# Pairs of weight chunks in one 2 MB transfer, and x added at the end of the output projection

## The chip, the cores and the metric

The kernel runs on one Trainium2 chip, as one program on 8 cores. Each core has its own TensorE (PE, products), VectorE (DVE), ScalarE (ACT), GpSimd (POOL), SyncE (SP, which here issues all transfers), 16 DMA engines and an on-chip memory of 128 partitions. The metric is the device time in microseconds of the slowest core.

## The reference

One layer of a hybrid decoder on 256 tokens of width 2048, all in float32:

```
xn = rms_norm(x)
q_a, k_a, v_a, o_a, if, q_b, k_b, v_b, gates = split(xn @ w_in)
h_a = rms_norm(mlstm(q_a, k_a, v_a, if)) * sigmoid(o_a)        # 4 heads
h_b = causal_attention(rms_norm(q_b), rms_norm(k_b), v_b)      # 8 heads, ALiBi
merged = sigmoid(g_A) * (h_a @ w_branch_a) + sigmoid(g_B) * (h_b @ w_branch_b)
x = x + merged @ w_out
x = x + relu(rms_norm(x) @ w_up)^2 @ w_down
```

The weights are large (w_up and w_down alone have 2 x 2048 x 8192 values) and the tokens few.

## The kernel before

The tokens are cut into 4 groups of 64, and two cores share a group: each makes one half of the output columns. Nothing is exchanged between cores, so every core reads nearly all weights itself, 220 MB.

**The stream.** The host packs the weights, in the order in which they are needed, into chunks of [128 rows, 2048 values], 1 MB with rows of 8 KB, one row for each partition. There are 208 chunks, the first 96 in `w_front` (input projection and the two branches), the rest in `w_back` (output projection `out`, 16 chunks; `up`, 64; `down`, 32). They land in a ring of 14 slots in the on-chip memory. SyncE (L259 to 270) walks over the chunks in order: from the fifteenth on it waits until TensorE has counted up `used` for the chunk that held the slot before (L264), then issues one transfer (L267) that counts up the slot's semaphore `landed`. The last chunk comes in two halves (L269, L270). One transfer is spread over the 16 DMA engines.

**The products.** TensorE takes the chunks in the same order. `own_rows` (L718) waits for a chunk (`chunk`, L713), multiplies (L732) and counts up `used`. `all_rows` does the same for three stages in which ScalarE and VectorE first split the weights into two parts. Everything else stands between these stages on TensorE's queue: transposes (`turn`, L764), attention scores, weighted sums.

**Around the output projection.** VectorE merges the branches in two halves of 512 columns (L687 to 691), TensorE turns each half (`turn_merged`), ScalarE keeps it in `mT` (L469). The 16 `out` chunks give two halves of x2, 8 chunks each, in the banks 0 and 1. The old x is added by TensorE itself: `begin_with_x(n)` (L971 to 977) starts the sum of half n with four products of the identity with x, which lies in two parts, `xn_hi` and `xn_lo`. `xn_lo` has the same addresses as `x_rows`, and `xn_hi` the same as `late`. VectorE copies a finished half to `x2` (L694), ScalarE squares it (L473), TensorE turns it (`turn_x2`), VectorE keeps it in `x2T` (L696), and the `up` products read it. In both kernels the order on each engine is as written in the code.

Of the kernel before, what the change touches and what calls it, by code (L numbers as in the profile page):

```python
# [25 lines left out]
P = 128  # L26
S, D, FF = 256, 2048, 8192
M = S // P
T = 64
# [3 lines left out]
N = 512  # L33
# [19 lines left out]
NN = D // BLOCK  # L53
# [3 lines left out]
CHUNK = 2048  # L57
TAIL = CHUNK // 2
RING = 14
# [4 lines left out]
FIRST, _at = {}, 0  # L64
# [2 lines left out]
    _at += _n  # L67
N_CHUNKS = _at
N_FRONT = FIRST["out"]
END = {name: FIRST[name] + n for name, n in SIZES}  # L70
SPLIT = {"kb0": 0, "kb1": KT, "ka": 2 * KT}
SPLIT_SLOTS = 4
# [10 lines left out]
F32 = mybir.dt.float32  # L83
# [6 lines left out]
def build_program():  # L90
    nc = bass.Bass("TRN2", target_bir_lowering=False)
    x_in = nc.dram_tensor("x_rows_in", [4, P, M, N], F32, kind="ExternalInput").ap()
    small_in = nc.dram_tensor("small_in", [P, N_SMALL], F32, kind="ExternalInput").ap()
    w_front = nc.dram_tensor("w_front", [N_FRONT, P, CHUNK], F32, kind="ExternalInput").ap()
    w_back = nc.dram_tensor("w_back", [N_CHUNKS - N_FRONT, P, CHUNK], F32, kind="ExternalInput").ap()
    out = nc.dram_tensor("out_part", [P, N], F32, kind="ExternalOutput").ap()

    with ExitStack() as ctx:
# [3 lines left out]
        def sem(name):  # L102
            return ctx.enter_context(nc.semaphore(name))
# [14 lines left out]
        xn_hi = shared("xn_hi", [P, M * D], F32R)  # L118
        late = sb("late", [P, KT * S])
# [43 lines left out]
        h_unread = part(early, 1536, N)  # L163

        x2 = part(x_rows, 0, NN * N, n=NN)
        x2T = part(x_rows, 1024, NN * N, n=NN, c=4)
        mT = part(x_rows, 2048, NN * N, n=NN, c=4)
        hbT = part(x_rows, 3072, N, c=4)
        haT = part(x_rows, 3584, N, c=4)
# [14 lines left out]
        ident = sb("ident", [P, P])  # L184
# [30 lines left out]
        pos_widened, pos_spread = sem("pos_widened"), sem("pos_spread")  # L215
        used = sem("used")
        zeros_made, w_if_zeroed, w_if_made = sem("zeros_made"), sem("w_if_zeroed"), sem("w_if_made")
        ident_made, own_made, masks_made = sem("ident_made"), sem("own_made"), sem("masks_made")
# [36 lines left out]
        @block.sync  # L255
        def _(sp):
            sp.dma_start(small[:, :], small_in).then_inc(small_landed, 16)
            x4 = x_rows[:, :].rearrange("p (m q n) -> p m q n", m=M, q=4)
            for c in range(N_CHUNKS):  # L259
                if c < 4:  # L260

                    sp.dma_start(x4[:, :, c, :], x_in[c]).then_inc(x_landed[c], 16)
                if c >= RING:
                    sp.wait_ge(used, c - RING + 1)  # L264
                src = w_front[c] if c < N_FRONT else w_back[c - N_FRONT]
                if c < N_CHUNKS - 1:
                    sp.dma_start(ring[:, c % RING, :], src).then_inc(landed[c % RING], 16)  # L267
                else:
                    sp.dma_start(ring[:, c % RING, 0:TAIL], src[:, 0:TAIL]).then_inc(landed[c % RING], 16)  # L269
                    sp.dma_start(ring[:, c % RING, TAIL:CHUNK], src[:, TAIL:CHUNK]).then_inc(tail_landed, 16)  # L270
            sp.wait_ge(out_made, 1)
            sp.dma_start(out, o_rows).then_inc(stored, 16)
            sp.wait_ge(stored, 16)
# [41 lines left out]
        def _(act):  # L315
# [30 lines left out]
            def split_weights(stage, first, last):  # L346

                for k in range(first, last):
                    n = SPLIT[stage] + k
                    c = FIRST[stage] + k // 4  # L350
                    if k % 4 == 0:
                        act.wait_ge(landed[c % RING], 16 * (c // RING) + 16)
# [66 lines left out]
            for m in range(M):  # L419
                last = act.activation(ka_rows[:, m, :], ps[:, 4 + m, :], ACT.Copy, scale=rstd[:, m:m + 1])  # L420
# [10 lines left out]
            for m in range(M):  # L431
                a = D * m
# [49 lines left out]
        def _(dve):  # L482
# [139 lines left out]
            for m in range(M):  # L622
                dve.wait_ge(xn_hi_made, m + 1)
                a = D * m
# [65 lines left out]
                dve.wait_ge(b_gated, n + 1)  # L690
                dve.tensor_tensor(g, g, gates[:, NN + n, :], ALU.add).then_inc(merged, 1)
            for n in range(NN):
                dve.wait_ge(used, FIRST["out"] + 8 * n + 8)
                dve.tensor_copy(x2[:, n, :], ps[:, n, :]).then_inc(x2_made, 1)  # L694
                dve.wait_ge(x2_turned, n + 1)
                scale_turned(x2T[:, n, :, :], 6 + n, "g_mlp", 8 * n).then_inc(x2T_kept, 1)  # L696
# [15 lines left out]
        def _(pe):  # L712
            def chunk(c):  # L713

                pe.wait_ge(landed[c % RING], 16 * (c // RING) + 16)
                return ring[:, c % RING, :]

            def own_rows(c0, chunks, tiles, width, feat, dst, first=0, last=None, ready=None, begun=False):  # L718


                k_end = chunks * tiles
                for i in range(first, chunks if last is None else last):
                    w = chunk(c0 + i)
                    for t in range(tiles):
                        k = tiles * i + t
                        if c0 + i == N_CHUNKS - 1 and t > 0:
                            pe.wait_ge(tail_landed, 16)
                        if ready is not None:
                            ready(k)
                        for h in range(HALVES):  # L730
                            a = (HALVES * t + h) * width
                            done = pe.matmul(dst(h), feat(k, h), w[:, a:a + width], start=k == 0 and not begun, stop=k == k_end - 1)  # L732
                    done.then_inc(used, 1)

            def all_rows(stage, bank, first=0, last=KT):
# [14 lines left out]
            def half_of(bank, a=0, n=N):  # L750
                return lambda h: ps[T * h:T * h + T, bank, a:a + n]
# [216 lines left out]

            m_feat, x2_feat, up_feat = tile_of_blocks(mT), tile_of_blocks(x2T), tile_of_blocks(upT)

            def begin_with_x(n):  # L971

                for h in range(HALVES):
                    a = BLOCK * n + N * h
                    dst = half_of(n)(h)
                    pe.matmul(dst, ident[:, 0:T], xn_hi[:, a:a + N].bitcast(F32), start=True, stop=False)
                    pe.matmul(dst, ident[:, 0:T], xn_lo[:, a:a + N].bitcast(F32), start=False, stop=False)
# [12 lines left out]
            turn_x2(1)  # L990
# [33 lines left out]
    return w.reshape(k // (P * tiles), tiles, P, n).transpose(0, 2, 1, 3).reshape(-1, P, tiles * n)  # L1024


def front_stream(w_in, w_a, w_b):
# [18 lines left out]
    return np.concatenate(parts, axis=0)  # L1046


def back_stream(w_out, w_up, w_down, half):
    order = [(n + half) % NN for n in range(NN)]  # L1050
    up = np.concatenate([w_up[BLOCK * n:BLOCK * n + BLOCK] for n in order], axis=0)
    parts = [packed(w_out[:, BLOCK * n:BLOCK * n + BLOCK], 2) for n in order]
    parts += [packed(up[:, BLOCK * b:BLOCK * b + BLOCK], 2) for b in range(N_UP)]
    parts.append(packed(w_down[:, BLOCK * half:BLOCK * half + BLOCK], 2))
    return np.concatenate(parts, axis=0)


# [38 lines left out]
```

## Time and profile before

| | us |
|---|---|
| runs shown | 668.92, 671.6, 671.98 (median 671.6) |
| the profiled execution | 668.39 |
| its span, slowest core (all: 662.1 to 666.8) | 666.8 |
| TensorE busy (76%) | 508.9 |
| VectorE busy (14%) | 94.2 |
| ScalarE busy (14%) | 90.2 |
| queue of the weight transfers, share of 16 DMA engines | 97.6% |

The span runs from the first to the last instruction of the slowest core. A share of 16 engines near 100% means that every DMA engine has a packet under way all the time, not that a packet could go no faster. Busy time of TensorE counts matmuls from their start to a modelled end. In the lists of transfers, "SPq" is the queue of SyncE.

### The profile page before, as it was taken

The page shows a single profiled execution, that of the slowest core. Times are in us where ns is not written, and L with a number is a line of the kernel's source. Part 1 is how long each engine was busy: PE and PEld are TensorE (multiplying, and loading weights), DVE is VectorE, ACT ScalarE, POOL GpSimd, SP SyncE. Part 2 cuts the span into 40 slices and gives each one's busy share as a digit, 9 for nine tenths or more (in the row PEclk, how much of TensorE's full clock was granted, in tenths as well). Part 3 has the DMA queues.
Part 4 walks back from the last instruction along what each step waited for, and adds up shares of the span by engine and source line. Part 5 has one row for each costly group of instructions (what it writes and reads, how often), then busy time and mean ns, then how long its engine had stood idle before and what let it go on. Part 6 is the DMA issues. An engine that isn't in the chain of part 4 may idle for free.

```text
span 666.8 us, 6941 instructions; the slowest of 8 cores (662.1 to 666.8 us)
## 1 busy us (share of the span) xinstructions
PE 508.9 (76%) x2706; PEld 245.6 (37%) x2706; DVE 94.2 (14%) x180; ACT 90.2 (14%) x193; POOL 8.9 (1%) x22
## 2 busy tenths in 40 slices
PE   6999999997989889576866666657766656655665
PEld 5755847633929466122312222212212212211111
DVE  4814314440201010001000000000000000000000
ACT  2645426250202011000000000000000000000000
POOL 0010010000000000000000000000000000000000
PEclk9999999999999999999999999998999999999999
DMA  8999999999999999999999999999999999999993
GB/s 244 336 335 338 339 330 335 346 343 346 328 334 334 347 343 344 321 343 343 344 346 328 343 335 343 346 323 341 347 349 342 331 337 348 344 337 343 330 351 123
DMA packets 31503, 221.01 MB, mean 331 GB/s; under 512 B 3440, under 2 KB 3568, under 8 KB 4976
## 3 DMA queue, kind: packets, MB, share of 16 engines
q1 hardware_dynamic: 31472, 220.57, 97.6%
q8 instruction: 22, 0.36, 0.2%
q14 instruction: 9, 0.07, 0.0%
HBM read 220.30 MB, written 0.26 MB: 331 GB/s over the span
## 4 chain that ended last, share of the span: by engine, by line
SPq 51%; PE 25%; DMA 20%; issue 2%; ACT 1%; DVE 1%; DVEq 0%; ACTq 0%
SPq L267 51%; DMA ring<-w_back 10%; PE ps L732 10%; DMA ring<-w_front 9%; PE ps L743 3%; PE ps L746 3%; PE ps L747 3%; PE ps L900 1%; PE ps L901 1%; PE ps L902 1%; PE ps L764 1%; DMA x_rows<-x_rows_in 1%; PE ps L812 1%; ACT xh L362 0%; SPq L264 0%
## 5 line engine op out<-in xcount | busy, mean ns | idle before, releaser
L732 PE MATMUL ps<-ring,x_rows 128*64 128x512 f32 x768 | 187.0, 606 | 100.9 <-DMA ring<-w_back 79.9
L732 PEld LDWEIGHTS ps<-ring,x_rows 128*64 128x64 f32 x768 | 55.8, 137 | 223.2 <-issue 223.2
L732 PE MATMUL ps<-ring,y 128*64 128x128 f32 (+2 forms) x640 | 90.2, 426 | 36.1 <-DMA ring<-w_back 36.1
L732 PE MATMUL ps<-ring,xT_own 128*64 128x512 f32 (+1 forms) x448 | 93.2, 565 | 11.4 <-DMA ring<-w_front 11.4
L732 PEld LDWEIGHTS ps<-ring,y 128*64 128x64 f32 x640 | 41.3, 136 | 83.8 <-issue 79.1
L732 PEld LDWEIGHTS ps<-ring,xT_own 128*64 128x64 f32 x448 | 31.7, 137 | 68.5 <-issue 66.1
L743 PE MATMUL ps<-w_parts,xh 128*128 128x512 f32 x96 | 39.0, 406 | 3.5 <-DVE w_parts L497 3.3
L747 PE MATMUL ps<-w_parts,xl 128*128 128x512 f32 x96 | 38.4, 400 | 0.0
L746 PE MATMUL ps<-w_parts,xh 128*128 128x512 f32 x96 | 38.4, 400 | 0.0
L497 DVE TENSOR_TENSOR w_parts<-ring,w_parts 128x512 fp32r<-128x512 f32 x48 | 31.8, 688 | 27.7 <-ACT w_parts L356 27.6
L356 ACT ACTIVATE w_parts<-ring 128x512 fp32r<-128x512 f32 x48 | 28.7, 630 | 27.9 <-PE ps L747 17.3
L479 ACT ACTIVATE late<-ps,x_r 128x512 f32<-128x512 f32 x8 | 5.5, 687 | 193.6 <-PE ps L732 169.4
L743 PEld LDWEIGHTS ps<-w_parts,xh 128*128 128x128 f32 x96 | 18.6, 193 | 8.0 <-issue 4.3
L747 PEld LDWEIGHTS ps<-w_parts,xl 128*128 128x128 f32 x96 | 18.6, 194 | 4.1
L746 PEld LDWEIGHTS ps<-w_parts,xh 128*128 128x128 f32 x96 | 18.6, 194 | 3.6
L707 DVE COPY y<-ps 128x512 f32<-128x512 f32 x8 | 5.5, 692 | 91.5 <-PE ps L764 91.5
L900 PE MATMUL ps<-pT_hi,xn_hi 128*128 128x256 f32 x64 | 18.3, 286 | 0.0
L901 PE MATMUL ps<-pT_lo,xn_hi 128*128 128x256 f32 x64 | 18.1, 283 | 0.0
L902 PE MATMUL ps<-pT_hi,xn_lo 128*128 128x256 f32 x64 | 18.1, 283 | 0.0
L705 DVE TENSOR_TENSOR late<-late 128x512 f32<-128x512 f32 x8 | 5.5, 692 | 87.0 <-ACT late L479 87.0
L655 DVE TENSOR_TENSOR y<-ps,small 128x512 f32<-128x512 f32 x12 | 8.3, 692 | 67.0 <-PE ps L902 67.0
L341 ACT ACTIVATE y<-ps,small 128x256 f32<-128x256 f32 x24 | 10.1, 472 | 22.0 <-PE ps L902 22.0
(156 smaller groups left out, 258.9 us busy)
## 6 DMA issues: line engine op xcount, KB each, us to landing
ring<-w_back SPq DMA_DIRECT2D x111, 1024.0 KB, 33.8
ring<-w_front SPq DMA_DIRECT2D x96, 1024.0 KB, 33.1
x_rows<-x_rows_in SPq DMA_DIRECT2D x4, 512.0 KB, 10.7
ring<-w_back SPq DMA_DIRECT2D x2, 512.0 KB, 29.9
out_part<-early SPq DMA_DIRECT2D x1, 256.0 KB, 2.1
small<-small_in SPq DMA_DIRECT2D x1, 92.5 KB, 2.0
```

The source lines that it names most:

```text
L267: sp.dma_start(ring[:, c % RING, :], src).then_inc(landed[c % RING], 16)
L341: last = act.activation(y[:, 2 * g + t, :, :], ps[:, Y_BANKS[g % 4], S * t:S * t + S].rearrange("p (j c) -> p j c", j=2), ACT.Copy, scale= ...
L356: act.activation(w_parts[:, 0, n % SPLIT_SLOTS, :], ring[:, c % RING, a:a + N], ACT.Copy).then_inc(hi_made, 1)
L497: dve.tensor_tensor(w_parts[:, 1, n % SPLIT_SLOTS, :], ring[:, (FIRST[stage] + k // 4) % RING, a:a + N], w_parts[:, 0, n % SPLIT_SLOTS, :] ...
L655: dve.tensor_tensor(y[:, 2 * g:2 * g + 2, :, :].rearrange("p t j c -> p t (j c)"), ps[:, Y_BANKS[g % 4], :].rearrange("p (t c) -> p t c", ...
L732: done = pe.matmul(dst(h), feat(k, h), w[:, a:a + width], start=k == 0 and not begun, stop=k == k_end - 1)
L743: done = pe.matmul(ps[:, bank + m, :], xh[:, k, tokens], w_hi, start=k == 0, stop=False)
L746: pe.matmul(ps[:, bank + m, :], xh[:, k, tokens], w_lo, start=False, stop=False)
L747: done = pe.matmul(ps[:, bank + m, :], xl[:, k, tokens], w_hi, start=False, stop=k == KT - 1)
L900: pe.matmul(y_sum, xn_hi[:, a:a + P], weights_hi(m), start=m == 0, stop=False)
L901: pe.matmul(y_sum, xn_hi[:, a:a + P], weights_lo(m), start=False, stop=False)
L902: last = pe.matmul(y_sum, xn_lo[:, a:a + P], weights_hi(m), start=False, stop=m == M - 1)
```

## The change

`cut_into_units` joins two neighbouring chunks whose slots are neighbours in the ring, 0 and 1, 2 and 3 and so on. The first 4 and the last 10 chunks stay alone; 97 pairs and 14 single chunks are left. The host lays out a pair as [128 rows, 4096 values], so a row is 16 KB and fills two slots of one partition. SyncE issues one transfer for a pair once both of its slots are free, and it counts up one semaphore, that of the first slot; whoever reads either chunk waits for that.

`begin_with_x` becomes `end_with_x`: the four products with the identity come after the 8 chunks of their half, and count up a new semaphore `x_added`, on which VectorE's copy to `x2` now waits. Since `xn_lo` is thereby read for longer, `x2T` moves from `x_rows` to an unused part of `late`.

```diff
+LAP = (2,) * 7
+HEAD, SINGLE, LAST = 4, N_CHUNKS - 10, (N_FRONT, N_CHUNKS - 2, N_CHUNKS - 1)
+def cut_into_units():
+    first, size = [], {}
+    c = 0
+    while c < N_CHUNKS:
+        slot, at = c % RING, 0
+        for n in LAP:
+            if at <= slot < at + n:
+                break
+            at += n
+        n = at + n - slot
+        if c < HEAD or c >= SINGLE:
+            n = 1
+        for end in LAST:
+            if c + n > end > c:
+                n = end - c
+        first.append(c)
+        size[c] = n
+        c += n
+    return first, size
+UNITS, UNIT_SIZE = cut_into_units()
+UNIT_OF = {c: u for u in UNITS for c in range(u, u + UNIT_SIZE[u])}
+def landings(c):
+    return sum(1 for u in UNITS if u <= UNIT_OF[c] and u % RING == UNIT_OF[c] % RING)
...
-        x2T = part(x_rows, 1024, NN * N, n=NN, c=4)
+        x2T = part(late, 2048, NN * N, n=NN, c=4)
...
-                if c >= RING:
-                    sp.wait_ge(used, c - RING + 1)
-                src = w_front[c] if c < N_FRONT else w_back[c - N_FRONT]
-                if c < N_CHUNKS - 1:
-                    sp.dma_start(ring[:, c % RING, :], src).then_inc(landed[c % RING], 16)
-                else:
+                if c in UNIT_SIZE:
+                    n = UNIT_SIZE[c]
+                    if c + n > RING:
+                        sp.wait_ge(used, c + n - RING)
+                    w, at = (w_front, c) if c < N_FRONT else (w_back, c - N_FRONT)
+                    src = w[P * CHUNK * at:P * CHUNK * (at + n)].rearrange("(p n) -> p n", p=P)
+                    if c < N_CHUNKS - 1:
+                        sp.dma_start(ring[:, c % RING:c % RING + n, :].rearrange("p s n -> p (s n)"),
+                                     src).then_inc(landed[c % RING], 16)
+                if c == N_CHUNKS - 1:
...
-                pe.wait_ge(landed[c % RING], 16 * (c // RING) + 16)
+                pe.wait_ge(landed[UNIT_OF[c] % RING], 16 * landings(c))
...
-                dve.wait_ge(used, FIRST["out"] + 8 * n + 8)
+                dve.wait_ge(x_added, n + 1)
                 dve.tensor_copy(x2[:, n, :], ps[:, n, :]).then_inc(x2_made, 1)
...
-            begin_with_x(0)
             turn_merged(0)
-            own_rows(FIRST["out"], 8, 2, N, m_feat, half_of(0), last=4, begun=True)
-            begin_with_x(1)
+            own_rows(FIRST["out"], 8, 2, N, m_feat, half_of(0), last=4)
             turn_merged(1)
-            own_rows(FIRST["out"], 8, 2, N, m_feat, half_of(0), first=4)
-            own_rows(FIRST["out"] + 8, 8, 2, N, m_feat, half_of(1), last=4, begun=True)
+            own_rows(FIRST["out"], 8, 2, N, m_feat, half_of(0), first=4, more=True)
+            end_with_x(0)
+            own_rows(FIRST["out"] + 8, 8, 2, N, m_feat, half_of(1), last=4)
             turn_x2(0)
-            own_rows(FIRST["out"] + 8, 8, 2, N, m_feat, half_of(1), first=4)
+            own_rows(FIRST["out"] + 8, 8, 2, N, m_feat, half_of(1), first=4, more=True)
+            end_with_x(1)
```

On SyncE's queue, after the transfers of x and the first chunks, there stood before (a chunk is 128x2048, half of one 128x1024):

```order
L267 DMA ring<-w_front 128x2048 x93
L267 DMA ring<-w_back 128x2048 x111
L269 DMA ring<-w_back 128x1024
L270 DMA ring<-w_back 128x1024
L272 DMA out_part<-early 128x512
```

and now:

```order
L306 DMA ring<-w_front 128x2048
L306 DMA ring<-w_front 128x4096 x46
L306 DMA ring<-w_back 128x4096 x51
L306 DMA ring<-w_back 128x2048 x9
L309 DMA ring<-w_back 128x1024
L310 DMA ring<-w_back 128x1024
L312 DMA out_part<-early 128x512
```

46 and 51 transfers of a pair stand where 92 and 102 of a chunk stood; the order of the data is the same.

On TensorE's queue at the output projection there stood before (L732 is `own_rows`, L764 a transpose, L976 and L977 the products that add x):

```order
L976 MATMUL ps<-xn_hi,ident 64x512
L977 MATMUL ps<-xn_lo,ident 64x512
L976 MATMUL ps<-xn_hi,ident 64x512
L977 MATMUL ps<-xn_lo,ident 64x512
L764 MATMUL ps<-ident,gates 128x128 x4
L732 MATMUL ps<-ring,x_rows 64x512 x16
L976 MATMUL ps<-xn_hi,ident 64x512
L977 MATMUL ps<-xn_lo,ident 64x512
L976 MATMUL ps<-xn_hi,ident 64x512
L977 MATMUL ps<-xn_lo,ident 64x512
L764 MATMUL ps<-ident,gates 128x128 x4
```

and now (L772, L804, L1016 and L1017 are the same lines in the new file):

```order
L804 MATMUL ps<-ident,gates 128x128 x4
L772 MATMUL ps<-ring,x_rows 64x512 x16
L804 MATMUL ps<-ident,gates 128x128 x4
L772 MATMUL ps<-ring,x_rows 64x512 x16
L1016 MATMUL ps<-xn_hi,ident 64x512
L1017 MATMUL ps<-xn_lo,ident 64x512
L1016 MATMUL ps<-xn_hi,ident 64x512
L1017 MATMUL ps<-xn_lo,ident 64x512
L772 MATMUL ps<-ring,x_rows 64x512 x16
L804 MATMUL ps<-ident,x_rows 128x128 x4
```

The four products that add x to the first half stood ahead of the first transposes of the merged branches; they now stand after the half's last chunk and ahead of the second half's first. Those of the second half moved in the same way, behind its last chunk.

## Rows read from the trace of the kernel before

**Rows 1.** The page, span in 40 slices: DMA engines, busy tenths, and GB/s.

```profile
DMA  8999999999999999999999999999999999999993
GB/s 244 336 335 338 339 330 335 346 343 346 328 334 334 347 343 344 321 343 343 344 346 328 343 335 343 346 323 341 347 349 342 331 337 348 344 337 343 330 351 123
```

**Rows 2.** Stretches: length, busy PE, PEld, DVE, ACT, POOL, PEclk, DMA share, GB/s.

```profile
20.00:140.00 120.00, 119.25 (x653) 77.17 (x653) 48.48 (x93) 55.98 (x124) 6.57 (x11) 1.00 1.00 338
140.00:280.00 140.00, 123.03 (x948) 78.05 (x946) 16.54 (x26) 19.01 (x41) 0.89 (x2) 1.00 1.00 338
280.00:640.00 360.00, 236.16 (x998) 74.11 (x994) 18.10 (x28) 8.14 (x14) 0.74 (x2) 1.00 1.00 340
```

**Rows 3.** Waits of TensorE and of SyncE's queue: us in total, times, longest.

```profile
PE ps L732 <- DMA ring<-w_back: 116.0, 103, 2.0
...
SPq L264 <- PE ps L732: 49.2, 28, 6.3
...
SPq L264 <- PE ps L743: 26.6, 8, 5.1
```

**Rows 4.** Chain that ended last, in order of time: start, us, what.

```profile
133.44 28.74 DMA ring<-w_front
...
628.01 31.74 DMA ring<-w_back
...
659.88 3.67 PE ps L732 x16
```

**Rows 5.** The page: queues (packets, MB, share), transfers (KB each, us to landing).

```profile
q1 hardware_dynamic: 31472, 220.57, 97.6%
q8 instruction: 22, 0.36, 0.2%
...
ring<-w_back SPq DMA_DIRECT2D x111, 1024.0 KB, 33.8
```

**Rows 6.** DMA packets and main queue from 280 to 640 us.

```profile
DMA packets 16803, 122.47 MB, mean 340 GB/s; under 512 B 1863, under 2 KB 1863, under 8 KB 1863
...
q1 hardware_dynamic: 16790, 122.29, 99.6%
```

**Rows 7.** DMA in 658.46:658.51, 659.54:659.59, 659.38:659.43, and 659.403:661.893.

```profile
q1 hardware_dynamic: 1, 0.01, 38.6%
...
q1 hardware_dynamic: 1, 0.00, 19.9%
...
q1 hardware_dynamic: 2, 0.00, 21.0%
...
q1 hardware_dynamic: 17, 0.07, 6.4%
```

**Rows 8.** Stretches near the end, columns as in the second group.

```profile
650.00:652.00 2.00, 0.94 (x6) 0.40 (x6) 0.00 (x0) 0.00 (x0) 0.00 (x0) 1.00 1.01 340
652.00:654.00 2.00, 1.07 (x6) 0.17 (x2) 0.00 (x0) 0.00 (x0) 0.00 (x0) 1.00 0.84 287
654.00:656.00 2.00, 1.01 (x6) 0.53 (x8) 0.00 (x0) 0.00 (x0) 0.00 (x0) 1.00 0.46 176
```

**Rows 9.** DMA packets and main queue from 650.5 to 652.5 us.

```profile
DMA packets 127, 0.65 MB, mean 324 GB/s; under 512 B 16, under 2 KB 16, under 8 KB 80
...
q1 hardware_dynamic: 127, 0.65, 99.9%
```

**Rows 10.** Timeline of TensorE and of VectorE: start, us, what, idle before.

```profile
315.82 1.08 PE L976 MATMUL ps<-xn_hi,ident 128*64 128x512 f32 x4
...
317.69 0.66 PE L764 MATMUL ps<-ident,gates 128*128 128x128 f32 x4
...
327.49 1.08 PE L976 MATMUL ps<-xn_hi,ident 128*64 128x512 f32 x4
...
341.41 1.94 PE L732 MATMUL ps<-ring,x_rows 128*64 128x512 f32 x8 [1.41 <-DMA ring<-w_back]
...
316.99 0.69 DVE L691 TENSOR_TENSOR gates<-gates 128x512 f32<-128x512 f32 x1 [0.17 <-DVE gates L689]
```

More of the change, by code:

```diff
@@ L93, in build_program @@
     small_in = nc.dram_tensor("small_in", [P, N_SMALL], F32, kind="ExternalInput").ap()
-    w_front = nc.dram_tensor("w_front", [N_FRONT, P, CHUNK], F32, kind="ExternalInput").ap()
-    w_back = nc.dram_tensor("w_back", [N_CHUNKS - N_FRONT, P, CHUNK], F32, kind="ExternalInput").ap()
+    w_front = nc.dram_tensor("w_front", [N_FRONT * P * CHUNK], F32, kind="ExternalInput").ap()
+    w_back = nc.dram_tensor("w_back", [(N_CHUNKS - N_FRONT) * P * CHUNK], F32, kind="ExternalInput").ap()
     out = nc.dram_tensor("out_part", [P, N], F32, kind="ExternalOutput").ap()
@@ L215, in build_program @@
         pos_widened, pos_spread = sem("pos_widened"), sem("pos_spread")
+        x_added = sem("x_added")
         used = sem("used")
@@ L351, in split_weights @@
                     if k % 4 == 0:
-                        act.wait_ge(landed[c % RING], 16 * (c // RING) + 16)
+                        act.wait_ge(landed[UNIT_OF[c] % RING], 16 * landings(c))
                     if n >= SPLIT_SLOTS:
@@ L713, in chunk, with own_rows @@
             def chunk(c):
-                pe.wait_ge(landed[c % RING], 16 * (c // RING) + 16)
+                pe.wait_ge(landed[UNIT_OF[c] % RING], 16 * landings(c))
                 return ring[:, c % RING, :]
-            def own_rows(c0, chunks, tiles, width, feat, dst, first=0, last=None, ready=None, begun=False):
+            def own_rows(c0, chunks, tiles, width, feat, dst, first=0, last=None, ready=None, more=False):
                 k_end = chunks * tiles
@@ L731, in own_rows @@
                             a = (HALVES * t + h) * width
-                            done = pe.matmul(dst(h), feat(k, h), w[:, a:a + width], start=k == 0 and not begun, stop=k == k_end - 1)
+                            done = pe.matmul(dst(h), feat(k, h), w[:, a:a + width], start=k == 0, stop=k == k_end - 1 and not more)
                     done.then_inc(used, 1)
@@ L969, in _, with end_with_x @@
             m_feat, x2_feat, up_feat = tile_of_blocks(mT), tile_of_blocks(x2T), tile_of_blocks(upT)
-            def begin_with_x(n):
+            def end_with_x(n):
                 for h in range(HALVES):
@@ L975, in begin_with_x @@
                     dst = half_of(n)(h)
-                    pe.matmul(dst, ident[:, 0:T], xn_hi[:, a:a + N].bitcast(F32), start=True, stop=False)
-                    pe.matmul(dst, ident[:, 0:T], xn_lo[:, a:a + N].bitcast(F32), start=False, stop=False)
-            begin_with_x(0)
+                    pe.matmul(dst, ident[:, 0:T], xn_hi[:, a:a + N].bitcast(F32), start=False, stop=False)
+                    last = pe.matmul(dst, ident[:, 0:T], xn_lo[:, a:a + N].bitcast(F32), start=False, stop=True)
+                last.then_inc(x_added, 1)
             turn_merged(0)
-            own_rows(FIRST["out"], 8, 2, N, m_feat, half_of(0), last=4, begun=True)
-            begin_with_x(1)
+            own_rows(FIRST["out"], 8, 2, N, m_feat, half_of(0), last=4)
             turn_merged(1)
-            own_rows(FIRST["out"], 8, 2, N, m_feat, half_of(0), first=4)
-            own_rows(FIRST["out"] + 8, 8, 2, N, m_feat, half_of(1), last=4, begun=True)
+            own_rows(FIRST["out"], 8, 2, N, m_feat, half_of(0), first=4, more=True)
+            end_with_x(0)
+            own_rows(FIRST["out"] + 8, 8, 2, N, m_feat, half_of(1), last=4)
             turn_x2(0)
-            own_rows(FIRST["out"] + 8, 8, 2, N, m_feat, half_of(1), first=4)
+            own_rows(FIRST["out"] + 8, 8, 2, N, m_feat, half_of(1), first=4, more=True)
+            end_with_x(1)
             pe.wait_ge(x2T_kept, 1)
@@ L1024, in packed, with in_units @@
     return w.reshape(k // (P * tiles), tiles, P, n).transpose(0, 2, 1, 3).reshape(-1, P, tiles * n)
+def in_units(chunks, at):
+    return np.concatenate([chunks[u - at:u - at + UNIT_SIZE[u]].transpose(1, 0, 2).reshape(-1) for u in UNITS
+                           if at <= u < at + len(chunks)])
 def front_stream(w_in, w_a, w_b):
@@ L1045, in front_stream @@
     parts += [packed(w[:, BLOCK * n:BLOCK * n + BLOCK], 2) for w in (w_b, w_a) for n in range(NN)]
-    return np.concatenate(parts, axis=0)
+    return in_units(np.concatenate(parts, axis=0), 0)
 def back_stream(w_out, w_up, w_down, half):
@@ L1054, in back_stream @@
     parts.append(packed(w_down[:, BLOCK * half:BLOCK * half + BLOCK], 2))
-    return np.concatenate(parts, axis=0)
+    return in_units(np.concatenate(parts, axis=0), N_FRONT)
 def kernel(x, norm_mix, w_in, b_if, norm_h_mlstm, norm_q_moba, norm_k_moba, w_branch_a, w_branch_b, w_out, norm_mlp, w_up,
```

## The prediction

> **What bounds the kernel now.** I read the slices of the span first. The row of the DMA engines stands at 9 tenths or more from the second slice to the last but one, and the GB/s under it stay between 321 and 351 [rows 1]. The table of three stretches sets TensorE beside it: 338, 338 and 340 GB/s at a DMA share of 1.00, with TensorE busy 119.25 of 120 us in the first and 236.16 of 360 us in the third [rows 2]. So the rate of the weight stream does not care what the computing engines do. Then the waits: TensorE waited 103 times for a chunk of w_back, 116.0 us in all, and SyncE waited 49.2 and 26.6 us for ring slots that TensorE had not yet freed [rows 3]. Do the waits of SyncE starve the stream? The chain of waits has one of them: the transfer issued at 133.44 us, the moment its slot came free, needed 28.74 us to land [rows 4]. A megabyte takes 1.049 MB / 340 GB/s = 3.1 us, so some nine transfers stood in the queue ahead of it. The median of 33.8 us from issue to landing [rows 5] says about eleven in the second half. The queue is never empty; the kernel ends when the stream ends. The end of the chain confirms it: the last whole chunk lands at 628.01 + 31.74 = 659.75 us, and 3.67 us of products follow [rows 4]. What counts is therefore how long the 16 DMA engines need for 220.57 MB.
>
> **What one row costs a DMA engine.** The queue's row gives 31472 packets [rows 5]: 128 rows per transfer, and 16 small packets per transfer that report its end, one per engine. So each engine carries 8 rows and one small packet of every transfer. From 280 to 640 us there are 16790 packets on the queue, 1863 of them small, at 99.6% of 16 engines [rows 6]: 0.996 x 16 x 360 = 5737 us, less 1863 x 9 ns for the small ones (their price follows), over 14927 rows: 383 ns for 8 KB. At the very end, when one engine is left, single rows can be timed, each alone in a stretch of 50 ns: 38.6% of 16 engines is 309 ns for 8 KB, 19.9% is 159 ns for 4 KB, and the stretch with a small packet besides shows 1.1% more, 9 ns [rows 7]. Twice 159 less 309 leaves 9 ns that a row costs whatever its length. These records overlap: 16 rows of 4 KB and a small packet would make 16 x 159 + 9 = 2553 ns, and started within 2490 ns [rows 7], 3.7 ns less for each. So a packet's fixed cost is 5.5 ns of the engine's time by the overlap, 9 ns without it. The other 74 ns of the 383 are waiting, since the same row took 309 ns alone: 19% of the stream's time is contention for the memory.
>
> **Part 1, pairs in one transfer.** Of 208 chunks, 194 come as 97 pairs. A pair saves each engine 8 rows and one small packet, 9 packets. 97 x 9 x 5.5 ns = 4.8 us; with 9 ns, 7.9 us. All 16 engines save it side by side, so it is time of the stream.
> How much of it gets through the contention? The tail shows how the rate goes with the engines' demand: share 1.01 gives 340 GB/s, 0.84 gives 287, 0.46 gives 176 [rows 8]. From 0.46 to 1.01 the rate rises by 164 per 0.55, that is 298 per unit against 340 in proportion: 0.88. The memory is contended, but a little more demand still brings nearly as much more data. (The other cores fade at about the same time, so the reading is for all together, which is what the change does too.) With 0.88 the saving is 4.2 to 6.9 us; I take the middle, 5.5 us. The ends of this term are 0, if the rate is a hard limit, and 7.9 us.
>
> **Part 2, do longer rows wait differently?** No row of the trace shows a 16 KB row of this queue. The nearest is the stretch from 650.5 to 652.5 us, with 64 rows of 4 KB among 47 of 8 KB and 16 small packets at 99.9% [rows 9]: 32.0 us less 0.1, less 47 x 383 ns, leaves 216 ns per 4 KB row, 57 ns of waiting where half of 74 would be 37. So a short row waited 20 ns more than its bytes explain. Carried over to rows of 8 KB, halving their number would save 97 x 8 x 20 ns = 15.5 us. Those rows are half rows with a gap behind each, unlike whole chunks, and there are few, so I take 1 us; the end above is 0.88 x 15.5 = 13.6 us of gain. The end below is a loss: if waiting grew by a tenth per byte, 97 x 16 x 7.4 ns = 11.5 us.
>
> **Part 3, coarser landings.** The first half of a pair is usable about 3.1 us later, and its slot is asked for only when the second slot of the pair is free too. In the stretch that waits for data TensorE has 1.94 us of work per chunk and then idles, 1.41 us at 341.41 [rows 10], 116.0 / 103 = 1.1 us on average [rows 3]; it will do two chunks, then idle for twice that. While it works 4 us on one pair, six other pairs, some 37 us of stream, are queued. Early on the slack is nine transfers against a delay of about two chunks. I cost this at nothing; without that cover it would be up to 3.1 us once. The first 4 and last 10 chunks land as before, so start and tail stay.
>
> **Part 4, adding x at the end.** begin_with_x(0) starts at 315.82 us, and the transposes behind it at 317.69, 1.87 us later. VectorE's last merging step ends at 316.99 + 0.69 = 317.68 us, so TensorE had to wait until then anyway. The second one starts at 327.49 [rows 10]. After the move each follows the last chunk of its half: x2 comes 1.87 us later, VectorE's copy and ScalarE's square behind it too. The transposes of x2 are four chunks further on TensorE's queue, over 8 us of products, so they find it ready. TensorE makes up the 1.87 us from the idle time between chunks. Cost nothing; if uncovered, 2 x 1.87 = 3.7 us. The new place of x2T takes nothing away: both of its regions are free by then. SyncE issues some hundred transfers fewer, which nobody waited for.
>
> **The sum.** 5.5 + 1.0 = 6.5 us gained. The profiled execution took 668.4 us with a span of 666.8, the runs shown 668.92, 671.6 and 671.98; the median lies 3.2 above the profiled one. From the profiled time it would be 661.9, from the median 665.1. I give all times against the mean of the four, 670.2: forecast **663.7 us**.
>
> **The rivals.**
> *No change, 670.2 us.* The memory is a hard limit for the cores together, and what an engine saves per row it waits longer. For it: 338 to 340 GB/s in every stretch [rows 2]. Against it: the tail's 0.88 [rows 8]. The same time comes out if the hardware cuts rows into 8 KB pieces; then only 97 x 9 ns are saved. Against that, the instruction queue moves 22 packets with 0.36 MB, 16 KB each [rows 5].
> The Trainium skill, HBM Reference, section Specifications, gives a core about 358 GB/s when both cores of a pair stream. By that, 340 is already 95% of what can be had, and this rival is the likely one; the trace agrees with the size, not with a flat top in its tail. The skill's DMA: Bandwidth & Descriptors, section iDMA fabric, reports about 702 GB/s for two cores that stream with rows of only 4 KB, 351 each: by that, short rows are not what holds this kernel at 340. No run here shows that.
> *Slower, 676 us.* A 16 KB row keeps an engine on one place of the memory for over 600 ns, so engines that meet there hinder each other longer. The point from which it decides: 4.8 us / (97 x 16 half rows) = 3.1 ns more waiting per 8 KB, 4% of the 74, eats the gain; 10% costs 11.5 - 4.8 = 6.7 us, times 0.88 about 6 us. For it: nothing in the trace tells how the wait goes above 8 KB. Against it: the 4 KB rows waited more per byte, not less [rows 9].
> *Much faster, about 651 us.* The 20 ns per row of part 2 hold for whole rows as well: 5.5 + 13.6 = 19 us. Against it: few rows, another layout.
>
> **How the numbers follow.** Chances: forecast (2 to 10 us gained, in the main over 0.5%) 0.43, much faster 0.13, no change 0.27, slower 0.17. A difference of 0.5%, 3.35 us, is about what can be told from no change here. That makes faster 0.56, same 0.27, slower 0.17. The range reaches down past the full fixed cost and half of part 2 (670.2 - 7.9 - 6.8 = 655.5, I put 654) and up over no change in a slow draw to half of the loss (673).
>
> **What would show it.** The queue's packets fall by 97 x 144 to 17504. Right: the time per 16 KB row in the middle stretch is below 2 x 383 by 10 to 15 ns, GB/s there rise from 340 to about 343, TensorE's waits for w_back halve in number and not in sum. No change: the row takes 766 ns. Slower: above that, GB/s under 338. Starved: DMA share under 0.98 somewhere before 640 us. Wrong in part 4: TensorE waits on VectorE or ScalarE in the up stage. I am wrong above all if waiting does not go by bytes.

## The result, and the profile after

| | before | after |
|---|---|---|
| median of 8 runs each, us | 672.38 | 668.34 |
| lowest to highest, us | 668.92 to 673.18 | 664.09 to 672.03 |
| ratio after / before, 95% interval | | 0.9931 [0.9907, 0.9956] |
| the profiled execution, us | 668.39 | 668.59 |
| its span, slowest core, us | 666.8 | 667.0 |

The change made the kernel faster by 0.7%: 0.0069 x 672.4 = 4.6 us by the ratio, 4.0 us by the medians. The forecast was 663.7 us, a gain of 6.5 against the mean of four runs. The two profiled executions are no measure of it: that of before lies below all eight of its runs, that of after just above its median. So the profile is read for rates and counts, the gain from the ratio.

The page of the kernel after: DMA engines in busy tenths and GB/s over 40 slices, the main queue (packets, MB, share), the transfers (KB each, us to landing).

```profile
DMA  7999999999999999999999999999999999999993
GB/s 231 315 339 332 337 335 336 344 337 334 338 341 334 343 342 341 342 346 336 345 343 343 337 344 337 346 337 345 335 346 342 341 340 346 341 345 343 334 340 120
...
q1 hardware_dynamic: 17504, 220.57, 97.7%
...
ring<-w_back SPq DMA_DIRECT2D x51, 2048.0 KB, 39.1
ring<-w_front SPq DMA_DIRECT2D x46, 2048.0 KB, 34.7
```

31472 packets [rows 5] have become 17504 with the same bytes: 97 x 144 less. 39.1 us from issue to landing in w_back, at 3.1 us for each MB, are between twelve and thirteen chunks in flight, so the ring of 14 is nearly full there; in w_front 34.7 us are eleven. That is the cover that the prediction's part 3 counted on. The stream still has no hole [rows 1].

The same kernel, the three stretches, and behind them the 2 us at the end (columns as in [rows 2]).

```profile
20.00:140.00 120.00, 115.15 (x626) 76.78 (x626) 45.13 (x91) 51.18 (x117) 6.55 (x11) 0.99 1.00 335
140.00:280.00 140.00, 127.11 (x960) 80.56 (x956) 19.89 (x28) 24.56 (x51) 0.89 (x2) 0.98 1.00 340
280.00:640.00 360.00, 248.21 (x1008) 86.93 (x1009) 18.79 (x29) 8.14 (x14) 0.74 (x2) 0.93 1.00 342
...
650.00:652.00 2.00, 0.62 (x4) 0.00 (x0) 0.00 (x0) 0.00 (x0) 0.00 (x0) 1.00 1.00 303
652.00:654.00 2.00, 1.22 (x6) 0.57 (x8) 0.00 (x0) 0.00 (x0) 0.00 (x0) 1.00 0.77 274
654.00:656.00 2.00, 1.48 (x8) 0.40 (x6) 0.00 (x0) 0.00 (x0) 0.00 (x0) 1.00 0.49 201
```

338, 338 and 340 GB/s [rows 2] have become 335, 340 and 342. The gain is in the later stages; in the first 140 us this execution is behind.

Packets and the main queue of the kernel after from 280 to 640 us, and the only packet of its core that started in the 50 ns from 301.04 us, a row of 16 KB.

```profile
DMA packets 8806, 122.96 MB, mean 342 GB/s; under 512 B 977, under 2 KB 977, under 8 KB 977
...
q1 hardware_dynamic: 8795, 122.80, 99.8%
...
q1 hardware_dynamic: 1, 0.02, 76.4%
```

The stretch at 301.04 us shows a row of 16 KB still as one packet: 0.764 x 16 x 50 ns = 611 ns, where 8 KB took 309 when one engine was left [rows 7]. So rows are not cut into 8 KB pieces. In the stream, 0.998 x 16 x 360 us less 977 x 9 ns are 5740 us over 122.80 MB, or 14990 times 8 KB: 383 ns, as before. The queue carried 122.80 MB here against 122.29 [rows 6], 0.42% more: 0.2% is share (99.8 against 99.6%), 0.14% the time of 886 fewer small packets, (1863 - 977) x 9 ns of 5760 us, and the time per byte gave next to nothing in this execution.

Waits of TensorE and of SyncE's queue, in the kernel after.

```profile
PE ps L772 <- DMA ring<-w_back: 104.0, 55, 3.2
...
PE ps L772 <- ACT x_rows L509: 0.9, 1, 0.9
...
SPq L302 <- PE ps L772: 492.6, 94, 15.8
SPq L302 <- PE ps L783: 72.4, 6, 14.9
```

TensorE waits half as often and 1.7 times as long each time, 104.0 us in 55 waits against 116.0 in 103 [rows 3]. SyncE's waits for ring slots rise from 49.2 and 26.6 us to 492.6 and 72.4, which looks alarming and is not: the DMA share beside them is 1.00.

The prediction did not reckon with one thing: between 280 and 640 us the granted clock of TensorE, which now works on two chunks without a break, was 0.93 in this execution and 1.00 before, and TensorE was busy 248.21 us instead of 236.16 [rows 2]. These 12 us came out of its waiting, 116.0 to 104.0, so they cost nothing here, but leave less of it.

The end of the chain of waits of the kernel after (start, us, what).

```profile
628.62 31.43 DMA ring<-w_back
660.19 3.67 PE ps L772 x16
663.95 0.69 DVE early L749
```

The kernel ends as before [rows 4]: the last whole chunk lands, 3.67 us of products follow.

The timeline of TensorE and of VectorE around the added x (start, us, what, idle before).

```profile
343.54 3.65 PE L772 MATMUL ps<-ring,x_rows 128*64 128x512 f32 x16 [1.97 <-DMA ring<-w_back]
346.99 1.08 PE L1016 MATMUL ps<-xn_hi,ident 128*64 128x512 f32 x4
...
349.93 3.65 PE L772 MATMUL ps<-ring,x_rows 128*64 128x512 f32 x16 [1.00 <-DMA ring<-w_back]
...
356.36 3.65 PE L772 MATMUL ps<-ring,x_rows 128*64 128x512 f32 x16 [2.78 <-DMA ring<-w_back]
...
349.04 0.69 DVE L734 COPY x_rows<-ps 128x512 f32<-128x512 f32 x1 [24.68 <-PE ps L1017]
```

x is added right behind the half's last chunk, VectorE copies at 349.04, and TensorE still waits for the next pair: 1.00 us before 349.93, 2.78 us before 356.36 where it stood at 1.97 us before the addition. The addition filled waiting time.

### The profile page after: what moved, and what is told of

It reads as the page before. It is cut to its first block, busy times and chain, and to the rows that moved or that the text cites. A ratio compares the mean times of both kernels' runs of the same rounds, so it can differ in the third digit from the quotient of the medians.

```text
span 667.0 us, 6752 instructions; the slowest of 8 cores (659.9 to 667.0 us)
## 1 busy us (share of the span) xinstructions
PE 521.5 (78%) x2706; PEld 260.4 (39%) x2706; DVE 94.2 (14%) x180; ACT 90.4 (14%) x193; POOL 8.9 (1%) x22
## 3 DMA queue, kind: packets, MB, share of 16 engines
q1 hardware_dynamic: 17504, 220.57, 97.7%
## 4 chain that ended last, share of the span: by engine, by line
DMA 72%; PE 24%; SPq 3%; issue 1%; DVE 0%; ACT 0%; ACTq 0%; DVEq 0%
DMA ring<-w_back 46%; DMA ring<-w_front 26%; PE ps L772 13%; SPq L306 3%; PE ps L783 2%; PE ps L786 2%; PE ps L787 2%; PE ps L940 1%; PE ps L941 1%; PE ps L942 1%; PE ps L804 0%; SPq L298 0%; PE ps L907 0%; DVE w_parts L537 0%; ACT w_parts L396 0%
## 5 line engine op out<-in xcount | busy, mean ns | idle before, releaser
L772 PE MATMUL ps<-ring,late 128*64 128x512 f32 x512 | 130.3, 654 | 59.1 <-DMA ring<-w_back 59.0
L772 PE MATMUL ps<-ring,y 128*64 128x128 f32 (+2 forms) x640 | 91.0, 436 | 31.1 <-DMA ring<-w_back 31.1
L772 PE MATMUL ps<-ring,xT_own 128*64 128x512 f32 (+1 forms) x448 | 95.2, 579 | 11.0 <-DMA ring<-w_front 11.0
L772 PEld LDWEIGHTS ps<-ring,late 128*64 128x64 f32 x512 | 43.3, 149 | 139.8 <-issue 139.8
L772 PE MATMUL ps<-ring,x_rows 128*64 128x512 f32 x256 | 65.0, 653 | 30.0 <-DMA ring<-w_front 15.2
L772 PEld LDWEIGHTS ps<-ring,y 128*64 128x64 f32 x640 | 43.8, 139 | 77.1 <-issue 72.3
L772 PEld LDWEIGHTS ps<-ring,xT_own 128*64 128x64 f32 x448 | 33.3, 140 | 68.5 <-issue 66.1
L772 PEld LDWEIGHTS ps<-ring,x_rows 128*64 128x64 f32 x256 | 22.1, 148 | 70.0 <-issue 70.0
## 6 DMA issues: line engine op xcount, KB each, us to landing
ring<-w_back SPq DMA_DIRECT2D x51, 2048.0 KB, 39.1
ring<-w_front SPq DMA_DIRECT2D x46, 2048.0 KB, 34.7
```

## Experiments

Three batches ran on three chips, on which the kernel before took 679.33, 669.32 and 669.24 us. So each ratio is against the kernel before on the same chip. The edits are against the kernel after where nothing else is said. In the expectations, theory A is the prediction's: what counts is the number of packets that a DMA engine works off. Theory B says that the size of a transfer counts (fewer, larger ones), not that of its rows. E and F concern four chunks in one transfer and are told there.

### Which part of the change brings the gain?

**x_end_only**: the addition of x at the end, but no pairs.

```diff
-LAP = (2,) * 7
+LAP = (1,) * 14
```

> Only the second half of the change: x is added at the end, every chunk is a transfer of its own as before (31472 packets). The prediction's part 4 costs this at nothing: ratio to before 1.000, within 0.3%. If adding x at the end were what brought the 0.7%, the ratio would be 0.993 here.

Measured: 680.18 us, 1.0017 [0.9994, 1.0040]. No effect that can be told.

**pairs_only**: the pairs, with x added first as before.

```diff
-        x2T = part(late, 2048, NN * N, n=NN, c=4)
+        x2T = part(x_rows, 1024, NN * N, n=NN, c=4)
...
-                dve.wait_ge(x_added, n + 1)
+                dve.wait_ge(used, FIRST["out"] + 8 * n + 8)
...
+            begin_with_x(0)
             turn_merged(0)
-            own_rows(FIRST["out"], 8, 2, N, m_feat, half_of(0), last=4)
+            own_rows(FIRST["out"], 8, 2, N, m_feat, half_of(0), last=4, begun=True)
+            begin_with_x(1)
...
```

> Only the first half of the change: pairs with 16 KB rows, x added at the start as before (17504 packets). If the pairs are the whole gain: ratio 0.993, 4 us below before. If they need the later addition of x to pay: 0.997 to 1.000. A middle stretch with 383 ns per 8 KB, as in the changed kernel, and fewer packets.

Measured: 673.73 us, 0.9922 [0.9901, 0.9943]. The pairs are the whole gain, 5.3 us on this chip.

**pairs_cut**: 2 MB transfers with rows of 16 KB in the source, but the two slots of a pair lie apart in the ring, so that each row goes as two packets of 8 KB.

```diff
+def at_slot(c):
+    return c % RING % 2 * (RING // 2) + c % RING // 2
...
+                    if n == 2:
+                        place = ring[:, :, :].rearrange("p (h s) n -> p h s n", h=2)[:, :, c % RING // 2, :]
+                        sp.dma_start(place, src.rearrange("p (h n) -> p h n", h=2)).then_inc(landed[c % RING], 16)
...
-                return ring[:, c % RING, :]
+                return ring[:, at_slot(c), :]
...
```

> As the changed kernel, 2 MB transfers from 16 KB source rows, but the two halves of a pair stand apart in the ring, so each row goes as two packets of 8 KB (29920 packets). Theory A, the number of row packets counts (the prediction's fixed cost per row): nearly nothing is left of the gain, ratio 0.999. Theory B, the size of the transfer and the order of the memory counts, not the row: the gain stays, ratio 0.993.

Measured: 679.53 us, 1.0001 [0.9985, 1.0017]. Half as many transfers, the same landings, the same layout in the source as the kernel after, and the gain is gone. Theory B falls. The 97 small packets per engine that it still saves would be worth some 0.6 us by A, less than the interval shows.

Packets and the main queue from 280 to 640 us, of x_end_only:

```profile
DMA packets 16577, 120.81 MB, mean 336 GB/s; under 512 B 1839, under 2 KB 1839, under 8 KB 1839
...
q1 hardware_dynamic: 16565, 120.64, 99.6%
```

of pairs_only:

```profile
DMA packets 8650, 122.33 MB, mean 340 GB/s; under 512 B 961, under 2 KB 961, under 8 KB 961
...
q1 hardware_dynamic: 8638, 122.16, 99.7%
```

and of pairs_cut:

```profile
DMA packets 15644, 120.62 MB, mean 335 GB/s; under 512 B 928, under 2 KB 928, under 8 KB 928
...
q1 hardware_dynamic: 15633, 120.47, 99.8%
```

336, 340 and 335 GB/s follow the packets. By the sum used above, 8 KB took 388.4, 384.5 and 390.3 ns, so on this chip the 16 KB row is 7.8 ns below two of 8 KB.

**pairs_in_two**, meant as another test of B: a pair as two transfers of 1 MB with rows of 16 KB, each of 64 partitions.

```diff
-    return sum(1 for u in UNITS if u <= UNIT_OF[c] and u % RING == UNIT_OF[c] % RING)
+    return sum(UNIT_SIZE[u] for u in UNITS if u <= UNIT_OF[c] and u % RING == UNIT_OF[c] % RING)
...
-                        sp.dma_start(ring[:, c % RING:c % RING + n, :].rearrange("p s n -> p (s n)"),
-                                     src).then_inc(landed[c % RING], 16)
+                        place = ring[:, c % RING:c % RING + n, :].rearrange("p s n -> p (s n)")
+                        for r in range(0, P, P // n):
+                            sp.dma_start(place[r:r + P // n, :], src[r:r + P // n, :]).then_inc(landed[c % RING], 16)
```

> As the changed kernel, 16 KB rows, but a pair goes as two transfers of 1 MB, 64 partitions each (19056 packets). Theory A (rows count): the gain stays but for 97 x 5.5 ns, ratio 0.993 to 0.994. Theory B (size of the transfer counts): back to before, ratio 0.999.

Measured: 891.1 to 988.7 us, median 950.8. The fastest is 1.31 times the time before, the slowest 1.46 times, which no theory had. Its page, GB/s in 40 slices, and its stretch from 100 to 300 us (columns as in [rows 2]), and core 6 from 600 to 700 us:

```profile
GB/s 250 227 217 214 219 217 217 218 218 220 222 219 217 219 221 225 224 228 226 230 242 249 245 238 243 238 233 237 237 243 251 282 313 327 349 325 358 345 294 246
```

```profile
100.00:300.00 200.00, 142.00 (x728) 80.34 (x728) 31.51 (x54) 36.39 (x74) 2.03 (x3) 0.85 1.01 218
...
600.00:700.00 100.00, 69.02 (x310) 25.07 (x312) 6.23 (x9) 2.75 (x4) 0.00 (x0) 1.00 1.01 379
```

218 GB/s with all engines occupied: in this stretch transfers of one half of the partitions, first one and then the other, went at less than two thirds of the rate. The Trainium skill, SBUF — State Buffer, section "Door 1: The DMA port swizzle", says that the rate depends on how many of 16 ports the partitions reach, and that partitions 0 to 63 reach eight; half of its 436 GB/s would be an estimate of 218, and the trace agrees with 214 to 222 from the third slice to the fifteenth. But in the same execution the same kind of transfers later went at 313 to 358 GB/s on this core (slices 33 to 38) and at 379 on core 6, where all eight cores were still at work. So it is no fixed bound on a queue of such transfers; what it hangs on besides was not tried. The run says nothing on A against B; pairs_odd_even below takes its place.

### What does a packet cost?

**rows_4k**, against the kernel before: each row of 8 KB goes as two packets of 4 KB, as the two halves of a slot lie apart. 207 chunks x 8 rows are 1656 more packets for each engine; transfers, landings and waits stay.

```diff
...
-        ring = sb("ring", [P, RING, CHUNK])
+        ring = sb("ring", [P, 2, RING, TAIL])
...
-                    sp.dma_start(ring[:, c % RING, :], src).then_inc(landed[c % RING], 16)
+                    sp.dma_start(ring[:, :, c % RING, :], src.rearrange("p (h n) -> p h n", h=2)).then_inc(landed[c % RING], 16)
...
```

> The kernel before with every 8 KB row cut into two packets of 4 KB (the ring holds the two halves of a chunk apart); transfers and the order in the memory are as before. 1656 packets more per engine. Theory A (every packet costs the stream some 5.7 ns, as the pairs alone gave: 0.0075 x 679 us / 873 packets per engine): 9.4 us more, ratio 1.014. Theory C (the memory's rate is a hard limit and only the pairs' fewer places in it helped): 1.000.

Measured: 679.87 us, 1.0163 [1.0143, 1.0184], 10.9 us: 6.6 ns for each packet. Packets and queue from 280 to 640 us:

```profile
DMA packets 30922, 119.32 MB, mean 331 GB/s; under 512 B 1822, under 2 KB 1822, under 8 KB 30910
...
q1 hardware_dynamic: 30910, 119.15, 100.0%
```

331 GB/s at a share of 1.00, where the kernel before had 340 on another chip [rows 6]. Going down from 8 KB costs what going up brings, packet for packet, though nothing lands in coarser units here.

**dummies**: behind each of 76 pairs a transfer of 8 bytes per partition from `small` into unused memory, which nobody reads. They are 684 packets more for each engine and hardly a byte.

```diff
...
+                if c >= END["ka"] + RING and UNIT_SIZE.get(c) == 2:
+                    i = 2 * (pads % 256)
+                    pads += 1
+                    sp.dma_start(spare[:, i:i + 2], small[:, 0:2]).then_inc(padded, 16)
...
```

> The changed kernel, and behind each of 76 pairs (from the stage after ka on) one more transfer of 8 bytes per partition from one place of the on-chip memory to another, which nobody reads: 684 packets more per engine that don't touch the big memory. Theory A (a packet's fixed time in the engine is what counts): 684 x 5.7 ns = 3.9 us back, ratio to before 0.998 to 0.999. Theory D (what counts is the start of a row in the big memory): the gain stays, 0.992 to 0.993.

Measured: 673.82 us, 1.0055 [1.0036, 1.0075]. Against the kernel after, 0.9931 or 0.9905 on two other chips, that is 0.0124 to 0.0150 of 669.3, 8.3 to 10.0 us or 12 to 15 ns for each packet: twice the price of a row's packet. Its transfers on the page, and the queue from 280 to 640 us:

```profile
oa<-small SPq DMA_DIRECT2D x76, 1.0 KB, 28.0
```

```profile
q1 hardware_dynamic: 16763, 121.53, 99.9%
```

The direction is A's: packets cost the stream time even where they take nothing from the large memory. Why such a packet costs twice as much stays open, and with it whether all of a row's price is the engine's own time.

### Does it go on, with longer rows or otherwise?

**quads**: four chunks in a transfer where the ring allows it, rows of 32 KB, 11312 packets.

```diff
-LAP = (2,) * 7
+LAP = (4, 4, 4, 2)
```

> As the changed kernel, with units of 4, 4, 4 and 2 chunks per lap of the ring: 32 KB rows in 4 MB transfers (11312 packets, 387 fewer per engine than with pairs). Theory A: 2.2 us less than with pairs, ratio to before 0.989 to 0.990. If coarser landings begin to cost: above 0.993, with a DMA share under 1.00 in some stretch.

Measured: 668.78 us, 1.0004 [0.9985, 1.0022]. 387 packets fewer for each engine than the kernel after should have given some 2.2 us more, at 5.7 ns each; instead the gain is lost. In its chain of waits TensorE works without a break to the end:

```profile
638.49 24.92 PE ps L772 x96
```

Two theories: the loss comes at the end, where TensorE has large units left when the stream stops (E), or everywhere, as rows over 16 KB wait longer (F).

**quads_late_pairs**: the quads up to chunk 139, pairs after it, single chunks at the end as in the kernel after.

```diff
-        for n in LAP:
+        for n in LAP if c >= 140 else (4, 4, 4, 2):
```

> Units of 4 chunks up to chunk 139, pairs up to chunk 197, single chunks at the end. Theory E (quads lost their gain at the end, where TensorE worked 24.9 us without a break behind landings of 4 MB): the gain of the pairs and of 261 packets fewer per engine, 0.990 to 0.991. Theory F (rows over 16 KB cost the stream more waiting everywhere): 0.996 to 1.000.

Measured: 669.51 us, 1.0009 [0.9988, 1.0031]. With the kernel after's end it is as slow as the quads, so the end alone doesn't explain the loss: E falls as the whole cause. The stretch from 140 to 280 us on core 5 of quads_late_pairs, on core 5 of the kernel after run on the same chip (after_again, below), and on core 0 of quads_late_pairs:

```profile
140.00:280.00 140.00, 139.87 (x946) 88.29 (x946) 22.09 (x32) 25.39 (x50) 0.00 (x0) 0.85 0.99 326
```

```profile
140.00:280.00 140.00, 139.87 (x962) 87.22 (x960) 22.08 (x32) 23.92 (x48) 0.00 (x0) 0.86 1.00 341
```

```profile
140.00:280.00 140.00, 131.40 (x990) 82.89 (x990) 22.08 (x32) 26.23 (x54) 0.19 (x1) 0.96 1.00 341
```

326 against 341 GB/s on core 5, the slowest of its run. But cores 0 to 3 of the same run had 338 to 341 with the same 32 KB rows, at a granted clock of 0.96; the low rates, 326 to 336, stand on cores 4 to 7, where the clock was 0.85 to 0.86 and TensorE busy throughout. So F doesn't hold as it was written. Nor is the clock enough by itself: in after_again, cores 2 to 5 had 0.85 to 0.86 too, and 340 to 343 GB/s. That slots come free four at a time while TensorE is behind would fit both; it was not tried. In the quads themselves the rates lie nearer together, 334 to 337 GB/s on all cores from 20 to 140 us against 339 and 340 in pairs_odd_even (below) on the same chip, so there the cause stays open.

**pairs_odd_even**: a pair as two transfers of 1 MB, of its even and its odd partitions, rows of 16 KB. 19056 packets, 97 small ones per engine more than the kernel after.

```diff
-    return sum(1 for u in UNITS if u <= UNIT_OF[c] and u % RING == UNIT_OF[c] % RING)
+    return sum(UNIT_SIZE[u] for u in UNITS if u <= UNIT_OF[c] and u % RING == UNIT_OF[c] % RING)
...
-                        sp.dma_start(ring[:, c % RING:c % RING + n, :].rearrange("p s n -> p (s n)"),
-                                     src).then_inc(landed[c % RING], 16)
+                        place = ring[:, c % RING:c % RING + n, :].rearrange("p s n -> p (s n)")
+                        for r in range(n):
+                            sp.dma_start(place[r:P:n, :], src[r:P:n, :]).then_inc(landed[c % RING], 16)
```

> 16 KB rows in transfers of 1 MB again, but a pair's two transfers take the even and the odd partitions, so each covers the whole height of the on-chip memory (19056 packets). If covering only half of the partitions was what slowed the version in two halves to 951 us: the loss is gone and the ratio to before is 0.993 to 0.994 (theory A, rows count) or 0.999 (size of the transfer counts). If the slow thing is 64 partitions per transfer as such: above 1.2 again.

Measured: 662.29 us, 0.9899 [0.9882, 0.9916]. Transfers of 1 MB keep the whole gain, the second count against B; and what slowed pairs_in_two was which partitions a transfer covers, not that there were 64.

**after_again** is the kernel after, unchanged, beside **pairs_odd_even_2**, which is pairs_odd_even again, on one chip.

> The changed kernel once more, on the same chip as the three runs beside it, so that these can be set against it. Ratio to before 0.993, as it was.

> The version with even and odd partitions in two transfers again, beside the changed kernel. If its 0.990 was real: 0.990 here, 2 us below the changed kernel. If it was the chip: the two agree within 0.2%.

Measured: after_again 663.84 us, 0.9905 [0.9886, 0.9924], a gain of 6.4 us; pairs_odd_even_2 661.11 us, 0.9878 [0.9857, 0.9899], 8.2 us. Packets and queue from 280 to 640 us, of after_again:

```profile
DMA packets 8960, 123.71 MB, mean 344 GB/s; under 512 B 994, under 2 KB 994, under 8 KB 994
...
q1 hardware_dynamic: 8949, 123.56, 99.8%
```

and of pairs_odd_even_2:

```profile
DMA packets 9913, 124.12 MB, mean 345 GB/s; under 512 B 1893, under 2 KB 1893, under 8 KB 1893
...
q1 hardware_dynamic: 9901, 123.94, 99.7%
```

8 KB take 380.5 and 378.4 ns. Twice below the kernel after (0.9899 and 0.9878 against 0.9931 and 0.9905), pairs_odd_even has the lowest times of this study. Its lead over the kernel after on the same chip, 2.7 us, is not clear of the intervals, which overlap.

**chunks_odd_even**: the same order without longer rows, that is single chunks of 8 KB rows in two transfers. 207 small packets more per engine than before.

```diff
-LAP = (2,) * 7
+LAP = (1,) * 14
...
+                        for r in range(2):
+                            sp.dma_start(ring[r:P:2, c % RING, :], src[r:P:2, :]).then_inc(landed[c % RING], 16)
...
```

> Single chunks with 8 KB rows as before, each in two transfers of its even and its odd partitions; x is added at the end. 207 packets more per engine, so 1.2 us more by the price of a packet: ratio 1.002. If the order of even and odd rows in itself makes the memory wait less, as the 0.3% between that version of the pairs and the changed kernel hints: 0.996 to 0.999.

Measured: 668.08 us, 0.9981 [0.9968, 0.9994]. By the price of packets it should be at 1.002. So the order of even and odd partitions brings 2 to 3 us by itself; how it does that was not tried.

## Why the prediction was right, and where it was not

**The sum.** 663.7 us were forecast and 668.3 measured. Of the 4.6 us between them 2.2 are the base, 670.2 from four executions against a median of 672.4, and the rest is the gain, 4.0 by the medians where 6.5 were forecast.

**What bounds the kernel.** Right for this change: the DMA share stays at 1.00, the kernel still ends when the stream ends, and x_end_only shows that work moved on TensorE costs nothing. For four chunks in a transfer it is not shown.

**Part 1, the fixed cost of a packet.** Right in mechanism: number of packets, not size of transfers (pairs_cut, pairs_odd_even) nor the addition of x (x_end_only). That a packet costs the engine's own time, and not the memory's, rests on dummies alone, whose price is double. In size: the prediction had 5.5 us for 97 x 9 = 873 packets, 6.3 ns each. Measured: 5.3 ns for the change itself (4.6 us), 6.1 in pairs_only, 7.3 in after_again, 6.6 in rows_4k, where packets were added. The spread between chips is as large as the difference from the forecast. That the term came so near is in part luck: it is the middle between two readings of the same rows, 5.5 and 9 ns, and the lower one is 9 less 3.7, which is 5.3. The passing share of 0.88 doesn't stand as firmly as it was told: the same reading at the end of the kernel after gives (303 - 201) / (1.00 - 0.49) = 200 per unit against 303 in proportion, 0.66. Two stretches of 2 us each were too few.

**Part 2, longer rows.** This is the step that missed. The 1 us taken from the half rows at the end is not seen: in the profiled run 8 KB took 383 ns as before. Its upper end falls with rows_4k: if each 4 KB row waited 20 ns more than its bytes explain, 3312 of them per engine would add 66 us; the run added 10.9 in all, which the fixed cost alone explains. The sum was thus 6.5 where part 1 alone, 5.5, is nearest to the 4.6, 5.3 and 6.4 us measured.

**The test by the time of a row.** It missed too: 10 to 15 ns below 766 was written, and the profiled run had 766. The gain lay in share and in fewer small packets. On the other chip it was 7.8 ns. A gain of 0.7% can sit in any of three numbers, each known to 0.2%, so the test was too fine for one execution. GB/s, 342 for the forecast 343, was the sounder one.

**Part 3, coarser landings.** Right for pairs: waits halved in number, 55 for 103, and fell in sum only by the 12 us that the lower clock took, and the price per packet is the same in rows_4k, where nothing lands later. It is no rule: with four chunks all of the gain is gone. That the cover ran out there is argued, not shown.

**Part 4, x at the end.** Right: 1.0017 with an interval around one; in the up stage TensorE waits for data alone, and the one wait for ScalarE, 0.9 us, stands before the addition.

**The rivals.** No change, as a hard limit of the memory: not so, since on one chip 336 GB/s (x_end_only) became 340 (pairs_only), and on another 344 and 345 were reached. With 4 KB rows it was 331 and the time 1.6% longer, so the length of the rows does hold the stream back. Slower by longer waits of long rows: not at 16 KB; at 32 KB something of the kind is not excluded. Much faster: fallen with part 2.

## What to carry to other kernels

Where all DMA engines are occupied from end to end, count packets: with eight cores reading, each one an engine did not have to work off was worth 5 to 7 ns of the whole, between 4 and 16 KB and in both directions. Join rows step by step and measure each step: two chunks of a ring of 14 were free, four lost everything again. And try which partitions one transfer covers before concluding on sizes: halves by upper and lower partitions took at least 1.31 times the time, halves by odd and even ones had the lowest of all.

## What the runs showed of the hardware

- Back-to-back transfers of 64 neighbouring partitions moved 218 GB/s from 100 to 300 us, where 128 partitions moved 337 to 339 on the same chip (pairs_only, 140 to 280 us), and 64 with every second one 340 to 342 on another (pairs_odd_even). On core 6 they moved 379 from 600 to 700 us, so the loss is not fixed. The Trainium skill, DMA: Bandwidth & Descriptors, section Rules for kernel authors, advises against transfers to disjoint partition halves, since they go one after the other, and for one of 128 partitions. For the halves from 0 and from 64 the trace agrees, 891.1 us at the least against 673.73 on one chip; odd and even halves were not slower than one transfer, 661.11 against 663.84.
- A packet of 8 bytes between two places of the on-chip memory cost 12 to 15 ns of the stream (times of different chips compared), one of 4 to 16 KB only 5 to 7 beyond its bytes.
- The granted clock of TensorE was lower the more landed at once. In the profiled executions the means of the eight cores were 0.943 to 0.965 with single chunks (x_end_only) and 0.902 to 0.932 with pairs (pairs_only) on one chip; on another 0.945 to 0.967 with single chunks (rows_4k), 0.899 to 0.922 with pairs (pairs_odd_even) and 0.863 to 0.891 with four (quads). It is no strict order: one execution of chunks_odd_even had 0.834 to 0.934 with single chunks, its other eleven 0.905 to 1.000.
- SyncE's waits for ring slots told nothing of the stream here: 492.6 us in the kernel after and 49.2 before, both at a DMA share of 1.00. Before, SyncE was ahead by only eleven chunks (33.8 us at 3.1 each), so of the 14 slots the next was mostly free when it came to it; with 4 KB rows (rows_4k) a transfer landed after 22.9 us, and SyncE never waited for a slot. What held it back, perhaps a limit on packets under way, was not tried.
